# One pair of weight buffers for all stages of a decoder layer, with the first chunks of w_out and w_q loaded a stage ahead

### What does this kernel compute?

```python
h = rms_norm(x, norm_g[0]) * (1 + sc1) + sh1           # sh1 ... gt2 from silu(c) @ w_ada + b_ada
mix, kv_rows, gv = token_mixers(h, w_in, ...)          # h @ w_in; dilated attention and gMLP
x = x + gt1 * rms_norm(mix @ w_out, norm_g[1])
h = rms_norm(x, norm_g[2]) * (1 + sc2) + sh2
# peer(h, w_q, sub_keys, expert_u, expert_v):
qr = (h @ w_q).reshape(n, PEER_HEADS, 2, PEER_DKEY // 2)
sc = jnp.einsum('nhpc,pkc->nhpk', qr, sub_keys)        # then top 16 of 16 x 16 sums for each head
a = jax.nn.gelu(jnp.einsum('td,thkd->thk', h, expert_u[eidx]))
out = jnp.einsum('thk,thkd->td', gate * a, expert_v[eidx])
x = x + gt2 * rms_norm(out, norm_g[3])
```

### Which lines change?

The pair of buffers and its two semaphores are made once and live through all stages (`Weights`). The first stage loads chunks 0 and 1 of `w_out` behind its last chunks of `w_in`, and the front stage does the same after its last loads and ahead of its six copies of K and V rows. The output stage loads chunk 0 of `w_q` when it has used its chunk 6. Chunk 1 of `w_q` is still loaded by the routing stage, since its place is used in the output stage's norm tail. In the expert stage the buffer `v_more` (half of the gathered expert rows) is now a view of the pair.

```diff
+class Weights:
+    def __init__(self, ctx, nc):
+        self.w = ctx.enter_context(nc.sbuf_tensor("weights", [P, 2, KD, CK], F32))
+        self.ready = [nc.alloc_semaphore(f"weights_ready{j}") for j in range(2)]
+        self.view = lambda matrix: matrix[0].rearrange("(k p) n -> p k n", p=P)
+
+    def load(self, eng, matrix, c, col):
+        eng.dma_start(self.w[:, c % 2], self.view(matrix)[:, :, col:col + CK]).then_inc(self.ready[c % 2], 16)
+
+    def wait(self, eng, before, c):
+        eng.wait_ge(self.ready[c % 2], 16 * (before + c // 2 + 1))
...
 # first_stage, sync engine
             for c in range(2, STEPS // 2 + 3):
                 sp.wait_ge(S["block_done"], min(2 * c - 2, STEPS))
                 if c < STEPS // 2:
-                    sp.dma_start(w[:, c % 2], w_view[:, :, B.column(2 * c):B.column(2 * c) + CK])\
-                      .then_inc(w_ready[c % 2], 16)
+                    weights.load(sp, w_in, c, B.column(2 * c))
+                elif c < STEPS // 2 + 2:
+                    weights.load(sp, w_out, c, (c - STEPS // 2) * CK)
...
 # front_stage, sync engine
+            for c in range(2):
+                sp.wait_ge(S["block_done"], STEPS - 2 + 2 * c)
+                weights.load(sp, w_out, c, c * CK)
             n = 0
             for g, (win, dil) in enumerate(WINDOWS):
...
 # output_stage, sync engine
+            def chunk_used(c):
+                if product:
+                    product.wait_for(sp, product.full, c + 1)
+                else:
+                    sp.wait_ge(acc_full[c % 2], NTL * (c // 2 + 1))
+
             for c in range(CHUNKS):
-                if product:
-                    product.wait_for(sp, product.full, c - 1)
-                else:
-                    after(sp, acc_full[c % 2], NTL * (c // 2))
-                sp.dma_start(w[:, c % 2], w_view[:, :, c * CK:(c + 1) * CK]).then_inc(w_ready[c % 2], 16)
+                if c >= 2:
+                    chunk_used(c - 2)
+                    weights.load(sp, w_out, c, c * CK)
...
-            if product:
-                product.wait_for(sp, product.full, CHUNKS)
-            for j in range(0 if product else 2):
-                sp.wait_ge(acc_full[j], NTL * CHUNKS // 2)
+            chunk_used(CHUNKS - 2)
+            weights.load(sp, w_q, 0, 0)
+            chunk_used(CHUNKS - 1)
             load_mods(sp, mods_d, SH2, vec[SH2], mod_in[SH2])
...
 # routing_stage, sync engine
             for c in range(CHUNKS):
                 for b in range(2):
                     after(sp, acc_full[b], c - 1)
-                sp.dma_start(w[:, c % 2], w_view[:, :, c * CK:(c + 1) * CK]).then_inc(w_ready[c % 2], 16)
+                if c:
+                    weights.load(sp, w_q, c, c * CK)
...
 # expert_stage
-        v_more = m.sb("v_more", [P, R, D])
+        v_more = weights.w[:].rearrange("p j k n -> p (j k n)").rearrange("p (e d) -> p e d", e=R)
```

More of the change, by code:

```diff
@@ L219, in modulation_stage @@
 def modulation_stage(nc, ident, ident_made, c_prompt, c_sample, condT, w_ada, b_ada, norm_g, mods_d, x_prompt, x_sample,
-                     w_in, hT, w, w_ready):
+                     w_in, hT, weights):
     with Stage(nc, "ada") as m:
@@ L255, in _ @@
             for j in range(2):
-                col = Blocks().column(2 * j)
-                sp.dma_start(w[:, j], w_in[0].rearrange("(k p) n -> p k n", p=P)[:, :, col:col + CK])\
-                  .then_inc(w_ready[j], 16)
+                weights.load(sp, w_in, j, Blocks().column(2 * j))
         @block.gpsimd
@@ L458, in count, with first_stage @@
         return sum(self.of[a][0] in kinds and (parity is None or a % 2 == parity) for a in range(s))
-def first_stage(nc, name, ident, hT, w, w_ready, mods_d, w_in, proj_d, kT_d, cache, gm_ln_g, gm_ln_b, w_s, b_s, mix_d,
+def first_stage(nc, name, ident, hT, weights, mods_d, w_in, w_out, proj_d, kT_d, cache, gm_ln_g, gm_ln_b, w_s, b_s, mix_d,
                 self_d, outs, ada_inputs):
@@ L483, in first_stage @@
     PRODUCTS = 29
-    w_view = w_in[0].rearrange("(k p) n -> p k n", p=P)
+    w = weights.w
     with Stage(nc, name) as m:
@@ L956, in _ @@
                 if s % 2 == 0:
-                    pe.wait_ge(w_ready[c % 2], 16 * (c // 2) + 16)
+                    weights.wait(pe, 0, c)
                 after(pe, S["copied"], s - 1)
@@ L1083, with front_stage @@
 OUT_ROUNDS, ROUTE_ROUNDS = 6, 6
-def front_stage(nc, name, ident, x_prompt, mods_d, w_in, proj_d, kT_d, qT_d, gm_ln_g, gm_ln_b, w_s, b_s, mix_d, outs,
+def front_stage(nc, name, ident, weights, x_prompt, mods_d, w_in, w_out, proj_d, kT_d, qT_d, gm_ln_g, gm_ln_b, w_s, b_s, mix_d, outs,
                 slots, scores_d):
@@ L1123, in front_stage @@
         hT = m.sb("hT", [P, KD, W])
-        w = m.sb("w", [P, 2, KD, CK])
+        w = weights.w
         ARENA = 2 * NEAR + 2 * F * P + 2 * IN * FAR + IN * GROUPS * NQF
@@ L1628, in _, with output_stage @@
                     spatial(STEPS - 1)
-def output_stage(nc, name, tiles, ident, x_prompt, x_sample, mods_d, w_out, mix_d, hT, x1_d, h2_d, slots=None, base=0,
+def output_stage(nc, name, tiles, ident, weights, before, x_prompt, x_sample, mods_d, w_out, w_q, mix_d, hT, x1_d, h2_d, slots=None, base=0,
                  ada_inputs=None):
@@ L1637, in output_stage @@
     HALF = KD // 2
-    w_view = w_out[0].rearrange("(k p) n -> p k n", p=P)
+    w = weights.w
     x_rows = rows_of(tiles, x_prompt[0], x_sample.rearrange("b s d -> (b s) d"))
@@ L1655, in output_stage @@
         acc = [] if product else [m.ps(f"acc{t}", [P, 512]) for t in range(NTL)]
-        mix_in, x_in, w_ready, acc_full, copied = (m.pair(s) for s in ("mix_in", "x_in", "w_ready", "acc_full", "copied"))
+        mix_in, x_in, acc_full, copied = (m.pair(s) for s in ("mix_in", "x_in", "acc_full", "copied"))
         mod_in = {s: m.sem(f"mod_in{s}") for s in vec}
@@ L1817, in chunk_pair @@
                 for j in range(2):
-                    pe.wait_ge(w_ready[j], 16 * i + 16)
+                    weights.wait(pe, before, 2 * i + j)
                     if product:
@@ L1940, in gate, with routing_stage @@
         dve.wait_ge(self.done, n + 1)
-def routing_stage(nc, name, tiles, ident, w_q, sub_keys, hT, scores_d, slots=None, base=0, ada_inputs=None,
+def routing_stage(nc, name, tiles, ident, weights, before, w_q, sub_keys, hT, scores_d, slots=None, base=0, ada_inputs=None,
                   mods_d=None):
@@ L1949, in routing_stage @@
     SEG = 2 * PH
-    w_view = w_q[0].rearrange("(k p) n -> p k n", p=P)
+    w = weights.w
     with Stage(nc, name) as m:
-        w = m.sb("w", [P, 2, KD, CK])
         qrT = m.sb("qrT", [P, SEG, W])
@@ L1959, in routing_stage @@
             "keys_in", "keys_turned", "keys_set", "scored", "sc_copied"))
-        w_ready, acc_full, copied, stored = (m.pair(s) for s in ("w_ready", "acc_full", "copied", "stored"))
+        acc_full, copied, stored = (m.pair(s) for s in ("acc_full", "copied", "stored"))
         ada = Modulation(m, nc, *ada_inputs, mods_d, Modulation.CHUNKS - ADA_FOURTH, ADA_FOURTH, 4, [m.ps("ada_acc", [P, 512])])\
@@ L2050, in _, with expert_stage @@
                 last.then_inc(scored, 1)
-def expert_stage(nc, ident, mods_d, x1_d, h2_d, scores_d, slots, base, experts, gates, outs):
+def expert_stage(nc, ident, weights, mods_d, x1_d, h2_d, scores_d, slots, base, experts, gates, outs):
     N = 512
@@ L2379, in program @@
         experts, gates = buffer("experts", [P, NT + 1, SLOTS], U32), buffer("gates", [P, NT + 1, SLOTS])
-        w_ready = [nc.alloc_semaphore(f"first_w_ready{j}") for j in range(2)]
-        with nc.sbuf_tensor("hT0", [P, KD, width(FIRST)], F32) as hT, nc.sbuf_tensor("w0", [P, 2, KD, CK], F32) as w:
+        weights = Weights(ctx, nc)
+        pairs = [n // CK // 2 for n in (WIN, D, D)]
+        before_out1, before_route1 = pairs[0], pairs[0] + pairs[1]
+        before_out2 = before_route1 + pairs[2]
@@ L2383, in program @@
+        before_route2 = before_out2 + pairs[1]
+        with nc.sbuf_tensor("hT0", [P, KD, width(FIRST)], F32) as hT:
             modulation_stage(nc, ident, ident_made, c_prompt, c_sample, condT, w_ada, b_ada, norm_g, mods_d, x_prompt,
-                             x_sample, w_in, hT, w, w_ready)
-            first_stage(nc, "first", ident, hT, w, w_ready, mods_d, w_in, proj_d, kT_d, cache, gm_ln_g, gm_ln_b, w_s, b_s,
-                        mix_d, self_d, outs, ada_inputs)
+                             x_sample, w_in, hT, weights)
+            first_stage(nc, "first", ident, hT, weights, mods_d, w_in, w_out, proj_d, kT_d, cache, gm_ln_g, gm_ln_b, w_s,
+                        b_s, mix_d, self_d, outs, ada_inputs)
@@ L2387, in program @@
         with nc.sbuf_tensor("hT1", [P, KD, width(FIRST)], F32) as hT:
-            output_stage(nc, "out1", FIRST, ident, x_prompt, x_sample, mods_d, w_out, mix_d, hT, x1_d, h2_d,
-                         ada_inputs=ada_inputs)
```

(16 more changed lines are left out.)

### Where does the old version spend its time?

One profiled execution on the slowest core, in us unless ns is written; L12 is line 12 of the kernel. 1 busy time (PEld: TensorE's weight loads), 2 busy tenths in 40 slices (PEclk: granted clock), 3 DMA queues, 4 the chain that ended last, 5 costly groups with the idle time before them and its releaser, 6 DMA issues.

```text
span 3974.2 us, 34607 instructions
## 1 busy us (share of the span) xinstructions
PE 3056.8 (77%) x11614; PEld 1675.8 (42%) x11614; DVE 2123.0 (53%) x3289; ACT 884.4 (22%) x2189; POOL 1252.7 (32%) x1119
## 2 busy tenths in 40 slices
PE   5697658689999977598777777777777777777775
PEld 2576557345565666455323222233233232232221
DVE  1114230577775744554565556566666665555543
ACT  1012110212443510201222222222222222222212
POOL 0100000234343223143444433334444443433332
PEclk7898879799999988799899999999999999999998
DMA  9899779799998789598999999999999999999997
GB/s 378 290 341 326 252 252 324 275 394 368 332 356 317 260 316 361 214 356 328 377 422 422 422 422 422 422 422 421 422 422 422 422 421 422 422 422 422 422 421 313
DMA packets 407076, 1464.67 MB, mean 369 GB/s; under 512 B 43785, under 2 KB 231057, under 8 KB 266417
## 3 DMA queue, kind: packets, MB, share of 16 engines
q0 software_dynamic: 151312, 1092.12, 66.8%
q1 hardware_dynamic: 229418, 356.80, 25.6%
q10 hardware_dynamic: 26224, 14.18, 1.2%
HBM read 1429.29 MB, written 38.52 MB: 369 GB/s over the span
## 4 chain that ended last, share of the span: by engine, by line
issue 25%; POOL 14%; DMA 13%; DVE 1%; ACT 0%; POOLq 0%; PE 0%; SPq 0%; DVEq 0%; ACTq 0%; PEldq 0%
DMA slots_u<-in_expert_u_dram,experts 11%; POOL slots_u L2152 6%; POOL exp_v_more L2153 4%; POOL slots_v L2153 3%; DMA slots_u<-in_expert_u_dram,exp_experts_s 1%; DVE slots_u L1049 0%; DMA exp_gain_s<-mods_d 0%; DVE exp_y L2174 0%; POOLq L2148 0%; DVE exp_y L2175 0%; PE exp_acc L2350 0%; ACT exp_acc L2252 0%; ACT exp_y L2251 0%; ACT L2254 0%; DVE exp_onehot L1895 0%
## 5 line engine op out<-in xcount | busy, mean ns | idle before, releaser
L2302 PE MATMUL exp_acc<-slots_v,exp_diag 128*128 128x512 f32 x1600 | 754.8, 617 | 266.3 <-ACT exp_diag L2242 254.3
L2302 PE MATMUL exp_acc<-exp_v_more,exp_diag 128*128 128x512 f32 x1568 | 749.2, 628 | 212.8 <-ACT exp_diag L2242 209.8
L1049 DVE CUSTOM_DVE_ANT_0 slots_u<-slots_u,exp_h_odd 128x2048 f32<-128x2048 f32 x256 | 586.8, 2292 | 538.4 <-DMA slots_u<-in_expert_u_dram,experts 535.8
L2152 POOL DMA_INDIRECT slots_u<-in_expert_u_dram,experts x392 | 381.9, 974 | 1053.2 <-DVE slots_dots L1049 963.6
L1049 DVE CUSTOM_DVE_ANT_0 slots_u<-slots_u,slots_h 128x2048 f32<-128x2048 f32 x256 | 584.7, 2289 | 240.0 <-DMA slots_u<-in_expert_u_dram,experts 206.6
L2302 PEld LDWEIGHTS exp_acc<-slots_v,exp_diag 128*128 128x128 f32 x1600 | 295.8, 194 | 725.1 <-ACT exp_diag L2242 409.3
L2302 PEld LDWEIGHTS exp_acc<-exp_v_more,exp_diag 128*128 128x128 f32 x1568 | 299.1, 199 | 661.5 <-issue 453.1
L1609 PE MATMUL front_low<-front_hT,front_w 128*128 128x384 f32 x1408 | 490.1, 499 | 22.4 <-DMA front_w<-in_w_in_dram 21.7
L1055 ACT ACTIVATE slots_gelu<-slots_dots 128x1 f32<-128x1 f32 x520 | 105.5, 203 | 1619.2 <-DVE slots_dots L1049 1610.0
L1036 POOL DMA_INDIRECT slots_u<-in_expert_u_dram,experts x120 | 225.5, 1879 | 694.3 <-DVE slots_sum L1069 664.3
L1069 DVE SCALAR_TENSOR_TENSOR slots_sum<-slots_v,slots_weight,slots_sum 128x2048 f32<-128x2048 f32 x116 | 272.0, 2345 | 199.7 <-ACT slots_weight L1062 198.8
(11 more groups left out here) (380 smaller groups left out, 2380.2 us busy)
## 6 DMA issues: line engine op xcount, KB each, us to landing
w<-in_w_in_dram SPq DMA_DIRECT2D x22, 2048.0 KB, 11.0
front_w<-in_w_in_dram SPq DMA_DIRECT2D x44, 1024.0 KB, 14.5
ada_ada_w<-in_w_ada_dram SPq DMA_DIRECT2D x16, 2048.0 KB, 24.2
first_ada_w<-in_w_ada_dram SPq DMA_DIRECT2D x16, 2048.0 KB, 14.6
out_w<-in_w_out_dram SPq DMA_DIRECT2D x16, 2048.0 KB, 21.6
route_w<-in_w_q_dram SPq DMA_DIRECT2D x16, 2048.0 KB, 17.1
out_ada_w<-in_w_ada_dram SPq DMA_DIRECT2D x8, 2048.0 KB, 19.7
route_ada_w<-in_w_ada_dram SPq DMA_DIRECT2D x8, 2048.0 KB, 19.3
```

The costliest lines, as they stand in the source:

```text
L1049: self.nc.vector.tensor_tensor_reduce(u, u, h2, 1.0, 0.0, ALU.mult, ALU.add, self.dots[:, e:e + 1])\
L2152: pool.indirect_dma_start(slots.u[:, j], None, slots.U, at).then_inc(slots.u_in[j], 16)
L2302: last = nc.tensor.matmul(acc[:, c * N:(c + 1) * N], lhsT, rows[:, c * N:(c + 1) * N], **flags)
```

### What were the times without the change?

| | |
|---|---|
| median of 3 runs | 3976.2 us (3971.78 to 3987.47) |
| profiled execution | 3976.05 us, span 3974.2 us |
| PE / DVE / POOL / ACT busy | 77% / 53% / 32% / 22% |
| DMA | 1464.67 MB, mean 369 GB/s |
| first stage's fused products with `w_in` | 126 to 412 us |
| first output stage, first routing stage begin | 443.7 us, 588.7 us |
| second output stage, second routing stage begin | 1406.7 us, 1682.7 us |

### What was predicted before the run?

The prediction took the transfer of first weights at four hand-overs, and DMA in the first output stage's body, to bound the kernel there. Its terms, 9 + 7 + 2 + 6 = 24 us, gave 3952 us, between 3942 and 3966.

### Faster or slower?

Faster: a run takes 0.51% less time than it did.

The kernel with the change took 3958.2 us (median of 12 runs, 3937.7 to 3968.2) against 3975.6 us (median of 12) for the kernel before: a ratio of 0.9949, 95% interval 0.9932 to 0.9965, or 14 to 27 us less. Single executions of either kernel lie up to 31 us apart. The profiled execution of the change took 3946.9 us, at the quick end, and that of before 3976.1 us; so the 29 us between the two profiles are more than the change is worth, and a stage is believed here only where several executions agree on it.

A forecast was written before the change was run, and what follows sets the result against it.

The forecast's parts named there:

- A DMA-bound stage gains from bytes taken out of it: First output stage, DMA share 1.01: product 3.5 us earlier, some 5.5 us off PE's 9.6 us idle; 9 us gained.
- the stretch with a DMA share of 0.03: Tail of the first stage, where two chunks of w_out (4.2 MB) were to move.
- The first routing stage, 8.3 us of wait of which a little is taken back: First routing stage: w_q chunk loaded early ends the 8.3 us wait; body at DMA share 0.96 may reclaim some; 7 us.
- The front stage's tail, held up by 3 us: Front stage's end: 4.2 MB of w_out ahead of six K and V copies can put it off by 3 us.
- the stretch where DMA was 0.71 busy: Front stage's tail: the DMA share from which the forecast took its possible 3 us delay.
- the 5 us forecast for it: Second output stage: 3.2 us of wait and perhaps 2 us of the last mix tile's transfer, which competed with weights.
- 2 us of gain: Second output stage's gain, net of the front stage's end slipping by 3 us: 2 us.
- The second routing stage, 6.0 us and no more, since PE is its limit: Second routing stage: PE is its limit once it runs, so the 6.0 us wait removed is kept; 6 us.
- The sum: Whole kernel: 9 + 7 + 2 + 6 = 24 us less, so 3952 us; faster given chance 0.60.
- Slower by both tails being held up: Front and first stage tails each slip 12 us, DMA-bound bodies absorb routing gains; about 3985 us; slower given 0.04.

### Why was the prediction nearly right, and which of its terms were wrong?

**Main cause.** The change made the kernel 14 to 27 us faster (ratio 0.9949) because at three of the four places the first weights of a stage, for which PE stood idle at its start and which in the first output stage DMA had no time to spare for, are now loaded before the stage ahead of it has ended. The fourth place, `w_out` in the front stage, brought nothing that can be measured. The shared pair of buffers alone, with all loads at their old places, gave 1.0006. The early loads alone gave 0.9971 (the first chunk of `w_q`, in both passes), 0.9973 (`w_out` in the first pass) and 1.0001 (`w_out` in the front stage); their sum, 0.55%, agrees with the measured 0.51% within the intervals.

Eight profiled executions, with none, some or all of the early loads, price each place. The means of the executions without and with the load in question:

| what | without | with | difference | forecast |
|---|---|---|---|---|
| first output stage | 145.3 (4) | 135.8 (4) | -9.5 us | -9 |
| first routing stage | 118.1 (4) | 112.2 (4) | -5.9 us | -7 |
| front stage's tail, weights ahead of the copies | 38.8 (5) | 47.7 (2) | +8.9 us | +3 |
| second output stage | 275.4 (5) | 270.6 (3) | -4.8 us (single ones differ by up to 13) | -5 |
| second routing stage | 212.6 (4) | 198.9 (4) | -13.7 us (single ones differ by up to 13) | -6 |

They add up to -25 us, inside the timed 14 to 27. The first three rows repeat to within 3 us from one execution to the next; of the last two only the moment of the stage's first product does, which came 2.7 us sooner in the second output stage and 6.2 us sooner in the second routing stage.

**A DMA-bound stage gains from bytes taken out of it: right.** The forecast was that the first output stage, DMA share 1.01, would gain 3.5 us at its start and 5.5 us in its body, since 4.2 MB fewer pass through it. With these loads alone early, its product began 3.4 us sooner and its body took 87.6 us instead of 93.1, and PE's waits for `w_out` fell from 13.4 to 6.2 us. That the length of the body is set by DMA shows in two other executions with these loads: PE was busy for 3 us less in them, at a granted clock of 0.98 against 0.94, and idle for 8.8 us instead of 6.2, and the body took 87.5 us all the same.

The forecast put the moved bytes into the stretch with a DMA share of 0.03, the last 17 us of the first stage. They moved before it, at 410 to 430 us, where the share rose from 0.27 to 0.98. The reading was off, but there was room enough: over the 31.8 us from the last product with `w_in` to the next stage DMA had been 0.12 busy. With the loads this tail took 32.3 to 32.7 us in four executions, without them 31.8 to 32.2.

**The first routing stage, 8.3 us of wait of which a little is taken back: right.** 5.9 us were measured, 7 forecast. PE's waits for `w_q` in it were 17.6 us before and 11.8 after: the DMA-bound body kept some of them.

**The front stage's tail, held up by 3 us: wrong, it is 9.** The forecast took its price from the stretch where DMA was 0.71 busy and reckoned that the rest had room. But that stretch is the last part of the tail. The loads are issued at its start, where DMA was full (1.01 in the first 15 us), and over the whole tail of 38.8 us DMA was 0.90 busy, which leaves 3.9 us. 4.2 MB at the 357 GB/s of the first output stage are 11.8 us, so these numbers give an estimate of 11.8 - 3.9 = 8 us. Measured were 9.2 us in the kernel after, 48.0 instead of 38.8, and 8.6 us where these loads alone were early, 47.4; DMA was 0.99 and 0.98 busy over these tails.

The stage's end waits for small stores that bring out PE's last results, and they were late: the last two, of 192 KB, landed in 2.4 us in all five executions without these loads, and in 8.0, 9.7 and 11.6 us in the three with them. Issuing the six copies of K and V rows ahead of the weights brought only 3.3 us of the 9.2 back. The stores go out on another engine's queue than the weights and are still slowed. The Trainium skill says in "DMA: Bandwidth & Descriptors", section "Queues, rings and completion order", that each DMA engine takes turns between the queues it has work for, packet by packet. The trace fits that rule, with 2.4 us beside a DMA that runs empty and 8.0 to 11.6 us beside one filled with weights, but the turns themselves are not seen in it.

The next stage got back less than the 5 us forecast for it, as far as that is settled: its first product came 2.7 us sooner, and the other 2 us of the 4.8 in the table are inside the spread. 8.9 us lost against 4.8 gained would be a net loss of 4 us, where 2 us of gain were forecast; with these loads alone early the kernel was timed at 1.0001, with an interval from 7 us faster to 8 us slower, so the sign of the net stays open.

**The second routing stage, 6.0 us and no more, since PE is its limit: wrong, it is nearer 10 to 14.** The first wait of 6.0 us went, as forecast. But PE was its limit only on average (busy for 97% of the body); later chunks still came late in that stage, whose DMA also carries the gathers: without the early chunk PE was idle for 4.4 to 13.5 us of the body. In the waits of PE for `w_q` the kernel before shows

```profile
PE route_acc L2034 <- DMA route_w<-in_w_q_dram: 10.3, 2, 6.0
```

and the kernel after

```profile
PE route_acc L2055 <- DMA weights<-in_w_q_dram: 0.4, 2, 0.2
```

Without the early chunk these waits came to 10.3, 13.3, 19.5 and 11.5 us in four executions, with it to 0.4, 1.4, 3.1 and 4.3: on average 11.4 us less, 6 of them at the start. The other 2.2 us of the 13.7 are busy time of PE. One of the four executions without the chunk, of 221.7 us, weighs heavily: without it the difference is 10.6 us. One part of the difference between the two profiles is no effect of the change: in the score products at the end of this stage two groups of 32 took 5.47 us each before, at a granted clock of 0.69, and 3.84 us after, at 1.00, which is 3.3 us; the kernel with the shared pair and no early load also had the short tail, 23.5 us against 26.8, and in the means of four executions this tail is 24.3 us with and without the chunk. That one chunk fewer to fetch is why the later waits shrink is likely but was not isolated.

**The sum** of 24 us, for 3952 us, was near the 17 us between the medians and inside the interval partly by luck, as two errors went against each other: +6 us in the front tail, -8 us in the second routing stage. **Slower by both tails being held up**, the strongest way to be wrong, came about by half: the front stage's end slipped by 9.2 us of the 12 feared, the first stage's by less than 1 us. The difference is how much DMA time the tail has free: 28 us of 31.8 in the first stage, 3.9 us of 38.8 in the front stage.

### What carries over to other kernels?

Preload the next stage's weights into a tail whose DMA is mostly idle; it then pays twice, once for the wait at the hand-over and once for the bytes that a DMA-bound stage no longer moves. Before that, set the transfer time of the bytes against the idle DMA time of the whole tail, from the moment at which the loads are issued, and not against the share of one stretch. Where the bytes do not fit and the stage's end waits for its last small stores, they lengthen the tail (by 8.9 us here, for 4.8 us or less in the next stage), and their place on the queue changes only part of that. Leaving them where they were cost nothing that could be measured. A body with PE 97% busy can still hold several late chunks, so count its waits before capping what a preload can bring.

### What did the runs show of the hardware?

- Loads from the sync engine's queue slow stores of the scalar engine's queue: 192 KB landed in 2.4 us at the end of a tail that ran out of other work (five executions), and in 8.0 to 11.6 us with 4.2 MB more to move in it (three). The Trainium skill, "DMA: Bandwidth & Descriptors", section "Issuing engines are not separate DMA queues", says that different issuing engines give no DMA engines of their own; the trace agrees.
- Issuing itself takes longer with more already queued: the six copies held SP for 12.9 us in the kernel before and for 20.1 us behind the weights, so whatever stands after them in SP's program is put off as well.
